# Adaptive-norm modulation of layers 1 to 3 computed by VectorE instead of TensorE

### Which function is being tuned?

```python
def trunk_layer(x, cond, ...):
    mod = (jax.nn.silu(cond) @ w_ada + b_ada)[:, None, :]        # [1024] @ [1024, 6144]
    sh1, sc1, gt1, sh2, sc2, gt2 = jnp.split(mod, 6, axis=-1)
    u = rmsnorm(x, g_norm1) * (1 + sc1) + sh1
    ...
    x = x + gt1 * (merged @ w_out)
    u2 = rmsnorm(x, g_norm2) * (1 + sc2) + sh2
    x = x + gt2 * (jnp.square(jax.nn.relu(u2 @ w_ff1)) @ w_ff2)
```

### What does the change do?

For layers 1 to 3 the weights of the modulation are stored transposed: a block holds, for 2 x 128 outputs on the partitions, the 1024 weights of each. VectorE multiplies such a 128x1024 tile in place with the conditioning vector, which lies on every partition (`crep`), and the same instruction sums along the row into one column of `modfm`. There are 48 such products a layer: 30 after every second tile of the feed-forward's first product, 10 ahead of the second product's first residual addition, and 8 after additions 8 to 11. After the products 15, 23, 39 and 47 one addition brings in the bias. `crep` is made once at the start: two diagonal tiles of the conditioning vector, two matmuls with a constant, two copies. `Dg` moves into a part of `Cout`. Layer 0's modulation is as before.

```diff
-    w_ada = din("w_ada", [DEPTH, 24, 128, HALF])
+    w_ada = din("w_ada", [24, 128, HALF])
+    w_adaT = din("w_adaT", [DEPTH - 1, 24, 128, HALF])
...
-        Dg = sb("Dg", [128, 128, 2])
+        crep = sb("crep", [128, D], BF16)
...
+        Dg = Cout[:].rearrange("p g e -> p (g e)")[:, 0:256].rearrange("p (a b) -> p a b", a=128)
...
-        ADA_FF1 = [{i: (l + 1, k) for k, i in enumerate((11, 19, 27, 35, 43, 51, 59, 63))} if l + 1 < depth else {} for l in range(depth)]
-        ADA_FF2 = [{8 + k: (l + 1, 8 + k) for k in range(4)} if l + 1 < depth else {} for l in range(depth)]
+        MOD_END = [15, 23, 39, 47]
+        MOD_FF1 = {5 + 2 * j: j for j in range(30)}
+        MOD_FF2 = {7: range(30, 40), 8: range(40, 42), 9: range(42, 44), 10: range(44, 46), 11: range(46, 48)}
...
+        def load_mod(l, piece):
+            if l < depth and piece % 2 == 0:
+                ORDER.append((("modT", l, piece), (("adaT", l, piece // 2),)))
...
             for i in range(64):
...
-                if i in ADA_FF1[l]:
-                    assign_ada(*ADA_FF1[l][i])
+                if i in MOD_FF1:
+                    load_mod(l + 1, MOD_FF1[i])
...
                 for p in range(2):
                     ORDER.append((("ff2", l, kg, p), (("ff2", l, kg, 0, p),)))
+                    n = 30 + (kg * 2 + p) * 2
+                    if n in MOD_FF2[7]:
+                        load_mod(l + 1, n)
...
-                if i in ADA_FF2[l]:
-                    assign_ada(*ADA_FF2[l][i])
+                for piece in MOD_FF2.get(i, ()):
+                    load_mod(l + 1, piece)
...
+            if name == "adaT":
+                return w_adaT[l - 1, p], 2, d_modT.at(l, p * 2 + 1)
...
         @block.tensor
...
+            for i in range(2):
+                q.wait_ge(d_cdiag.pre(i))
+                mm(tile(("crep", i), d_crep.pre(i)), ones_mean_bf[:], tmp_b[i][:]).then_inc(p_crep.sem, 1)
...
-                        if i in ADA_FF1[l]:
-                            ada(*ADA_FF1[l][i])
...
-                    if i in ADA_FF2[l]:
-                        ada(*ADA_FF2[l][i])
...
         @block.vector
...
+            def modulation(l, piece):
+
+                if l == depth:
+                    return
+                wv, ld = weight("adaT", l, piece // 2)
+                q.wait_ge(ld)
+                q.wait_ge(d_crep.pre(1))
+                wv = wv[:, piece % 2, :]
+                v_.scalar_tensor_tensor(out=wv, in0=wv, scalar=1.0, in1=crep[:], op0=ALU.mult, op1=ALU.mult,
+                                        accum_out=modfm[:, l, piece:piece + 1]).then_inc(d_modT.sem, 1)
+                if piece in MOD_END:
+                    g = MOD_END.index(piece)
+                    part = slice(MOD_END[g - 1] + 1 if g else 0, piece + 1)
+                    q.wait_ge(d_modT.at(l, piece))
+                    tt(modfm[:, l, part], modfm[:, l, part], bada[:, l, part], ALU.add).then_inc(d_modb.sem, 1)
...
             squares_summed(0, 0, 0, 0, 1, 2, 3, 4)
+            q.wait_ge(d_init.pre(0))
+            q.wait_ge(a_sc.pre(0))
+            for i in range(2):
+                tt(tmp_b[i][:].rearrange("p (c j) -> p c j", c=4), ident_bf[:].unsqueeze(1).to_broadcast([128, 4, 128]),
+                   scond[:, i * 4:i * 4 + 4].unsqueeze(2).to_broadcast([128, 4, 128]), ALU.mult).then_inc(d_cdiag.sem, 1)
...
+            for i in range(2):
+                q.wait_ge(p_crep.pre(i))
+                copy(crep[:, half(i)], bank("crep", i), float(D)).then_inc(d_crep.sem, 1)
             for l in range(depth):
...
                 for i in range(5, 64):
                     hidden(i)
-                    if i in ADA_FF1[l]:
-                        ada(*ADA_FF1[l][i])
+                    if i in MOD_FF1:
+                        modulation(l + 1, MOD_FF1[i])
...
                 if l + 1 < depth:
-                    ada_AB(l + 1, 0, d_mod.pre(ADA_N[l + 1, 3]))
+                    ada_AB(l + 1, 0, mod_done(l + 1, 3))
+                for piece in MOD_FF2[7]:
+                    modulation(l + 1, piece)
                 for i in range(13):
                     x_ff(i)
...
-                    if i in ADA_FF2[l]:
-                        ada(*ADA_FF2[l][i])
+                    for piece in MOD_FF2.get(i, ()) if i > 7 else ():
+                        modulation(l + 1, piece)
```

More of the change, by code:

```diff
@@ L311, in build_program @@
         p_ada, p_ada0 = sig("p_ada"), sig("p_ada0")
+        p_crep = sig("p_crep")
         p_sq = sig("p_sq", per=4)
@@ L326, in build_program @@
         d_mod, d_mod0 = sig("d_mod"), sig("d_mod0")
+        d_modT = sig("d_modT", per=48, head=-48)
+        d_modb = sig("d_modb", per=4, head=-4)
+        d_cdiag, d_crep = sig("d_cdiag"), sig("d_crep")
         d_AB = sig("d_AB", per=2, head=4)
@@ L476, in build_program @@
             assign(("ada0", ng, p), ("ada", 0, ng, p))
+        for i in range(2):
+            assign(("crep", i))
+        def load_mod(l, piece):
+            if l < depth and piece % 2 == 0:
+                ORDER.append((("modT", l, piece), (("adaT", l, piece // 2),)))
         for l in range(depth):
@@ L562, in block_of @@
             if name == "ada":
-                return w_ada[l, rest[0] * 2 + p], KC, p_ada.pre(ADA_N[l, rest[0]]) if l or rest[0] > 3 else p_ada0.pre(ADA0.index((rest[0], p)))
+                return w_ada[rest[0] * 2 + p], KC, p_ada.pre(ADA_N[l, rest[0]]) if rest[0] > 3 else p_ada0.pre(ADA0.index((rest[0], p)))
+            if name == "adaT":
+                return w_adaT[l - 1, p], 2, d_modT.at(l, p * 2 + 1)
             if name == "pool":
@@ L599, in build_program @@
         for l in range(depth):
-            LAST[l] = max((k for k in NUM if k[1] <= l and k[0] != "ada" or k[0] == "ada" and k[1] <= l + 1), key=lambda k: NUM[k])
+            LAST[l] = max((k for k in NUM if k[1] <= l and k[0] != "adaT" or k[0] == "adaT" and k[1] <= l + 1), key=lambda k: NUM[k])
         def weight(*key):
@@ L832, in _ @@
                         q.wait_ge(d_dg.at(l))
-                        mm(ps[:, 0:256], ones_f[:], Dg[:].rearrange("p a b -> p (a b)")).then_inc(p_bc.sem, 1)
+                        mm(ps[:, 0:256], ones_f[:], Dg.rearrange("p a b -> p (a b)")).then_inc(p_bc.sem, 1)
                 proj_tm(l, "xp", ("xp", l), p_xp, None, range(8))
@@ L1233, in ada, with mod_done @@
                 ada_evac(l, ng, bank("ada", l, ng)[:, 0:4])
+            def mod_done(l, ng):
+                return d_modb.at(l, MOD_END.index(ng * 4 + 3)) if l else d_mod.pre(ADA_N[0, ng])
+            def modulation(l, piece):
[12 more added lines that the diff above has]
+                    tt(modfm[:, l, part], modfm[:, l, part], bada[:, l, part], ALU.add).then_inc(d_modb.sem, 1)
             def ada_AB(al, which, after):
@@ L1345, in _ @@
                 q.wait_ge(d_q2.at(l, 1))
-                tt(Dg[:], ident[:, :].unsqueeze(2).to_broadcast([128, 128, 2]),
+                tt(Dg, ident[:, :].unsqueeze(2).to_broadcast([128, 128, 2]),
                    Q2[:].unsqueeze(1).to_broadcast([128, 128, 2]), ALU.mult).then_inc(d_dg.sem, 1)
@@ L1523, in _ @@
                     if i == 31:
-                        ada_AB(l, 1, d_mod.pre(ADA_N[l, 9]))
+                        ada_AB(l, 1, mod_done(l, 9))
                     if i in HN:
@@ L1545, in x_out @@
                     q.wait_ge(p_out.at(l, i))
-                    q.wait_ge(d_mod.pre(ADA_N[l, 5]))
+                    q.wait_ge(mod_done(l, 5))
                     stt(x_fm[:, n, half(h)], bank("out", l, i), modfm[:, l, 16 + n:17 + n], x_fm[:, n, half(h)],
@@ L1553, in x_ff @@
                     q.wait_ge(d_xo.at(l, 15))
-                    q.wait_ge(d_mod.pre(ADA_N[l, 11]))
+                    q.wait_ge(mod_done(l, 11))
                     stt(x_fm[:, n, half(h)], bank("ff2", l, i), modfm[:, l, 40 + n:41 + n], x_fm[:, n, half(h)],
@@ L1787 @@
         "masks": cst["masks"], "ident": cst["ident"],
-        "w_ada": blocks(w_ada, range(0, 6 * D, 256), 256),
+        "w_ada": blocks(w_ada, range(0, 6 * D, 256), 256)[0],
+        "w_adaT": np.ascontiguousarray(A(w_ada)[1:].reshape(DEPTH - 1, D, 24, 2, 128).transpose(0, 2, 4, 3, 1).reshape(DEPTH - 1, 24, 128, HALF)),
         "bada": np.ascontiguousarray(A(b_ada).reshape(DEPTH, 48, 128).transpose(2, 0, 1).reshape(128, DEPTH * 48)),
```

### What did one profiled run look like?

The page is one execution under the profiler, slowest core; times in us unless marked ns, Lnnn a source line. Parts: engine busy times, 40 slices in busy tenths (PEclk is TensorE's granted clock), DMA queues, the critical chain, the costliest instruction groups (busy, mean ns, idle before and its releaser), DMA issues.

```text
span 2178.8 us, 35572 instructions; the slowest of 8 cores (2173.4 to 2178.8 us)
## 1 busy us (share of the span) xinstructions
PE 2085.4 (96%) x12154; PEld 1031.5 (47%) x12380; DVE 1027.7 (47%) x2125; ACT 754.4 (35%) x1511; POOL 220.7 (10%) x420
## 2 busy tenths in 40 slices
PE   3999999999999999999999999999999999999998
PEld 2554444444454444444445544444444544444445
DVE  2387666221248785521136867532023877652112
ACT  3344425320235432531043442443023454263102
POOL 1001110111101000111100100011110100000100
PEclk7999999999999999999999999999999999999999
DMA  9649795888535654599834844578983484345512
GB/s 179 125 110 159 113 174 87 142 148 149 100 68 130 124 91 84 85 155 155 137 56 98 171 84 87 87 115 144 149 131 49 121 151 70 68 78 87 93 34 78
DMA packets 75951, 243.17 MB, mean 112 GB/s; under 512 B 10240, under 2 KB 11776, under 8 KB 75776
## 3 DMA queue, kind: packets, MB, share of 16 engines
q0 software_dynamic: 59904, 213.02, 57.5%
q1 hardware_dynamic: 15872, 27.85, 4.2%
HBM read 422.31 MB, written 12.65 MB: 200 GB/s over the span
## 4 chain that ended last, share of the span: by engine, by line
PE 80%; DVE 8%; issue 6%; DMA 3%; ACT 2%; DVEq 0%; POOL 0%; SPq 0%; ACTq 0%; POOLq 0%
PE psum L618 80%; DVE s_C L1205 2%; DMA s_arena<-x 1%; DMA s_wslot<-w_ada 1%; DVE s_ftiles L1205 1%; DVE s_p0t L1205 1%; DMA s_wslot<-w_in 1%; DVE s_arena L1212 1%; DVE s_C L1208 1%; DVE s_vw_ext L1205 0%; ACT s_arena L954 0%; ACT s_u_fm L954 0%; DVE s_arena L1208 0%; DVEq L93 0%; ACT L954 0%
## 5 line engine op out<-in xcount | busy, mean ns | idle before, releaser
L618 PE MATMUL psum<-s_u_fm,s_wslot 128*128 128x512 bf16 x4237 | 976.9, 380 | 26.8 <-DMA s_wslot<-w_in 11.5
L618 PEld LDWEIGHTS psum<-s_u_fm,s_wslot 128*128 128x128 bf16 x4352 | 418.7, 98 | 505.2 <-issue 34.2
L618 PE MATMUL psum<-s_arena,s_wslot 128*128 128x512 bf16 x1994 | 474.4, 379 | 3.2
L618 PEld LDWEIGHTS psum<-s_arena,s_wslot 128*128 128x128 bf16 x2048 | 199.4, 98 | 238.0 <-issue 1.9
L1208 DVE SCALAR_TENSOR_TENSOR s_x_fm<-psum,s_modfm,s_x_fm 128x512 f32<-128x512 f32 x128 | 95.7, 750 | 399.5 <-PE psum L618 399.5
L954 ACT ACTIVATE s_ftiles<-psum 128x512 f32<-128x512 f32 x224 | 133.7, 597 | 376.0 <-PE psum L618 375.9
L954 ACT ACTIVATE s_tmpb<-psum 128x512 bf16<-128x512 f32 x256 | 151.7, 596 | 269.2 <-PE psum L618 268.2
L618 PE MATMUL psum<-s_wslot,s_u_fm 128*128 128x512 bf16 x992 | 229.0, 379 | 1.7
L954 ACT ACTIVATE s_ftiles<-s_x_fm 128x512 bf16<-128x512 f32 x108 | 63.5, 622 | 302.1 <-DVE s_x_fm L1208 302.1
L954 ACT ACTIVATE s_arena<-psum 128x512 bf16<-128x512 f32 x144 | 83.7, 593 | 198.3 <-PE psum L618 198.1
L618 PEld LDWEIGHTS psum<-s_wslot,s_u_fm 128*128 128x128 bf16 x1024 | 98.2, 98 | 108.3
(11 more groups left out here) (142 smaller groups left out, 1730.4 us busy)
## 6 DMA issues: line engine op xcount, KB each, us to landing
s_wslot<-w_in POOLq DMA_DIRECT2D x104, 512.0 KB, 9.2
s_wslot<-w_ff POOLq DMA_DIRECT2D x104, 512.0 KB, 7.7
s_wslot<-w_ada POOLq DMA_DIRECT2D x96, 512.0 KB, 11.4
s_wslot<-poolm POOLq DMA_DIRECT2D x36, 512.0 KB, 5.4
s_wslot<-w_branch POOLq DMA_DIRECT2D x24, 512.0 KB, 9.4
s_arena<-w_ff POOLq DMA_DIRECT2D x24, 512.0 KB, 15.6
c_out<-s_Cout SPq DMA_DIRECT2D x32, 258.0 KB, 8.5
s_wslot<-w_out POOLq DMA_DIRECT2D x16, 512.0 KB, 6.8
```

Of the source, the lines that this page charges most:

```text
L618: return t_.matmul(out, lhsT=lhsT, rhs=rhs, start=start, stop=stop)
```

### How long did it take before?

| | |
|---|---|
| time, median of 3 runs (lowest to highest) | 2179.95 us (2179.18 to 2181.14) |
| span of the profiled execution, slowest core | 2178.8 us (cores: 2173.4 to 2178.8) |
| TensorE busy | 2085.4 us, 96% |
| VectorE busy | 1027.7 us, 47% |
| ScalarE busy | 754.4 us, 35% |
| GpSimd busy | 220.7 us, 10% |
| chain that ended last | TensorE 80%, VectorE 8%, issue 6%, DMA 3%, ScalarE 2% |
| bytes moved by the core's DMA | 243.17 MB, mean 112 GB/s |

### What did the forecast say?

The prediction took the feed-forward to be bound by TensorE, busy for 59.58 of 60 us. Sum: 2180 - 29 + 1 = 2152 us, with up to some 12 us of lost overlap; range 2147 to 2165 us.

### Did it help?

Run time went down by 1.3%.

| | before | after |
|---|---|---|
| time, median (lowest to highest) | 2179.95 us (2179.18 to 2181.14) | 2151.61 us (2150.29 to 2152.36) |
| ratio, with its 95% interval | | 0.9872 [0.986, 0.9885] |
| span of the profiled execution, slowest core | 2178.8 us | 2150.8 us (cores: 2143.1 to 2150.8) |
| TensorE busy | 2085.4 us, 12154 instructions | 2060.3 us, 11022 instructions |
| VectorE busy | 1027.7 us | 1193.0 us |

The chip has a slower state, in which the cores of one die or of both show a lower granted clock (down to 0.81 where it is otherwise 0.99), and executions in it are left out here and in the experiments: of the kernel before one of four (2220.76 us; with it the median is 2180.55 us), of the kernel after none of four. By the medians the kernel is 2179.95 - 2151.61 = 28.3 us faster.

A forecast was written before the change was run, and what follows sets the result against it.

The forecast's parts named there:

- TensorE's blocks: Feed-forwards of layers 1 to 3: 36 blocks of one-column matmuls, 0.81 us each, leave TensorE's path, saving 29 us.
- The granted clock: TensorE in the feed-forward: granted clock of 1.00, which the change gives no reason to alter.
- VectorE's products: 48 per layer, at most 1.5 us each, between feed-forward tiles: two tiles need 2.4 of 3.45 us; late squares are absorbed.
- Loads: Weight loads: same bytes, slots freed by VectorE some 6 us later; a few microseconds of waits at most.
- a slower kernel by starvation: Three feed-forwards: DMA starves TensorE, 1 us lost per tile-pair, about 2240 us; slower by over 0.2% given 0.05.
- The start: Kernel start: two diagonals, two matmuls and two PSUM copies added, about 1 us of it on the path.

### Why was the prediction right?

It gave 2152 us with a range of 2147 to 2165; 2151.61 us was measured. The cause it named is the one that the runs show; that the number came out within 0.4 us is partly luck, since small terms that it lacked or had wrong cancel. In the mean of the eight cores the three feed-forwards gave 28.8 us, the start 2.6 us and the stretch between the feed-forwards of layers 0 and 1 0.4 us, while the stretch between those of layers 1 and 2 took back 1.6 us and the end 1.3 us. The terms, one by one:

**TensorE's blocks, forecast -29 us: right, and the main cause.** The modulation of layers 1 to 3 ran as 36 blocks of 32 one-column matmuls on an engine that had nothing to wait for. With them gone, each of the first three feed-forwards is 9.6 us shorter (6.4 + 3.2 us), 28.8 us in all, and the measured gain is 28.3 us by the medians. With the blocks alone put back into the changed kernel, with dummy operands, it took 2178.8 to 2184.4 us (kernel before beside it: 2179.39 to 2183.62 us, and once 2202.97 us). With the blocks alone taken out of the old kernel, it took 0.9872 of its time [0.983, 0.9915], level with the full change. The price was one that the trace showed directly: 0.80 to 0.81 us a block, 25 ns a matmul of one column. The Trainium skill, "TensorE: Matmul & The Clock Gate", section "Back-to-back issue gap", gives a floor of about 25 ns for matmuls of 1 to 64 columns; the trace agrees for one column. For 512 columns it states a sustained 131 ns; here they take 215.8 ns (64 in 13.81 us), near its figure of 216 ns for an isolated one, and the measurement decides.

**The granted clock, expected not to change: right.** It is 1.00 in the feed-forward before and after, which is the 2.4 GHz level, and the mean by core stays between 0.990 and 0.992.

**VectorE's products, forecast free: right, though the price was set too high.** Each of the 144 products was bounded at 1.5 us, against a gap of 1.30 us between two squares; it takes 1.22 us plus 0.08 us to read the sum. With 1.5 us every second square would have been late by 0.2 us; in fact none is, and the engine idles 0.16 us before it. That the room is what counts, and not a lucky fit, is shown by the kernel that ran each product twice: VectorE busy for 55.55 us of 60, every second square late by about 1.1 us, ratio to the kernel before 0.9866, and the same feed-forward stages to 0.01 us. With the products cut to a sixteenth of their length the stages were the same too.

**Loads, forecast a few microseconds of waits at most, with a slower kernel by starvation as the strongest way to be wrong: the waits on TensorE's side are zero.** The waits of the kernel after, VectorE's and then those of GpSimd, which issues the loads (us in total, times, longest), have these two lines on the products' blocks:

```profile
DVE s_wslot L1266 <- DMA s_wslot<-w_adaT: 25.6, 6, 5.1
...
POOL s_wslot L1679 <- DVE s_wslot L1266: 328.5, 57, 10.7
```

GpSimd waits 57 times for VectorE to free a slot, as it waited for TensorE before, and that is early enough.

VectorE waited 25.6 us in 6 places, two in each of the three feed-forwards. In the timeline the last such wait of layer 0 ends at 495.48 us, among the ten products ahead of the second product's additions, where the next work of VectorE comes only at 518.10 us; it costs nothing. TensorE shows no wait for a load in any of these feed-forwards, on any core. The prediction let the loads be asked for 7% more per microsecond; from 440 to 500 us the rate rose by 5%, from 149 to 157 GB/s, at a DMA share of 1.03 in place of 0.89. How near TensorE was to a wait is not shown: with the products run twice the same window moved 161 GB/s, still without one.

**The start, forecast +1 us: this term was wrong.** The eight cores reached the first residual addition of layer 0 at 333.2 to 338.5 us before (mean 335.5) and at 329.3 to 335.7 us after (mean 332.8). So the start became shorter, by 2.6 us in the mean, if anything, and not longer. The scatter between cores is larger than the term, but the other kernels go the same way: the old kernel with only its blocks removed has a mean of 335.6 us, the three variants of the changed kernel (blocks put back, products twice, products short) have 333.5 to 334.2 us. The matmuls for the replicated vector ran between two loads, and TensorE then stood idle for 4.59 us until its next weights landed (4.98 us before): the work fell into a wait that was there anyway. TensorE's waits for loads of `x`, `w_ada` and `w_in` on core 4 sum to 34.2 us before (8.1 + 14.6 + 11.5) and 29.9 us after (8.7 + 12.3 + 8.9). Why the first loads came a little sooner was not traced, so the shorter start is not credited to the products.

**What the prediction did not have: 1.6 us given back in layer 2, and 1.3 us at the end.** Taking 12 tiles a layer out of the plan turned the rotation of the PSUM banks, since each tile takes the next of eight. The last tile of the projection ahead of the scan lies in bank 3 in layer 2 now; before, it lay in bank 1 there, and in bank 3 in layer 1. The scan's first matmuls need banks 2 and 3 and so wait for that tile's copy. TensorE's timeline of the kernel after:

```profile
1175.78 0.40 PE L639 MATMUL psum<-s_vw_ext,s_arena 128*128 128x129 bf16 x4 [0.84 <-ACT s_arena L974]
```

The kernel before has the same wait of 0.84 us in layer 1 and none in layer 2, and the old kernel with only its blocks removed, whose banks are the old ones, has none in layer 2 either, where the stretch from layer 1's last feed-forward addition to layer 2's first addition took 261.9 to 262.0 us. The other half of the swap shows in layer 1: its tile moved from bank 3 to bank 1, the wait is gone there, and the stretch is 0.3 us shorter (263.03 to 262.69 us). In all kernels with the new banks layer 2's stretch took 263.5 to 264.0 us on nearly every core (264.2 to 264.8 us on three), whether the products were short, single or double and whether the blocks were there or not. So the loss comes with the new plan and neither with TensorE's blocks nor with VectorE's work. The bank explains the wait of 0.84 us, by the program and by these cases; a kernel that turns the rotation alone was not run. Of the other 0.7 us, 0.4 us coincides with one wait for VectorE's `s_tmpb` that the kernel before has not; with the products run twice that wait is absent and the stretch no shorter, so this part stays open.

Between the last residual addition and the end of the kernel 1.3 us more were spent in the mean of the eight cores (1.9 us on core 4). All of it lies behind the last calculation, which ends 6.77 us after that addition in every kernel and on every core. What is longer is the rest, in which SyncE's stores of the last results finish: 5.3 us before in the mean of the cores (4.9 to 6.0), 6.6 us after (5.9 to 7.6). The issuing of its last eight stores on core 4, before and after:

```profile
2170.27 4.46 SPq L1707 DMA_DIRECT2D y<-s_arena  x8
...
2140.34 5.33 SPq L1756 DMA_DIRECT2D y<-s_arena  x8
```

In the old kernel with only its blocks removed this rest took 5.0 us in the mean, in the three variants of the changed kernel 6.0 to 6.7 us. So it goes with the changed program and not with TensorE's blocks; what makes it is open.

### What carries over to other kernels?

Here a matrix-vector product on TensorE cost 25 ns per 128x128 block, for a single column of result, and on a TensorE that never waits this is time one to one; an engine that idles between tiles can take them for nothing if one piece, with its read-out, is no longer than the gap. Read the gap and its period from the timeline and compare the pieces with the period, not with the busy share: with two buffers, 2.6 us of products in a gap of 1.30 us were free, since two tiles' work still fitted into two tiles' time. When tiles are taken out of a plan that hands out PSUM banks in turn, look afterwards at the places that name fixed banks.

### What did the runs show of the hardware that was not expected?

The profiler's DMA share passed 1 (1.03 at 157 GB/s, 1.02 at 161 GB/s with the products twice) while TensorE had no wait for a load: a share near 0.9 still left room for 161 instead of 149 GB/s. And VectorE at 93% busy (55.55 of 60 us), writing its products over the slots that the DMA engines fill, did not lengthen TensorE's work: the feed-forward's stages stayed equal to 0.01 us. At the end of the kernel 4.9 to 7.6 us lie behind the last calculation, and they varied by kernel more than the calculation did, which took 6.77 us everywhere.
